# Products of the rwkv scan grouped by the number of weight rows instead of in turn

### What is the reference?

```python
def rwkv7_scan(r, w, k, v, a_vec, b_vec, state0, reverse):
    def step(S, inp):
        r_t, w_t, k_t, v_t, a_t, b_t = inp
        sa = jnp.einsum('bhij,bhj->bhi', S, a_t)
        S = S * w_t[:, :, None, :] + sa[..., None] * b_t[:, :, None, :] + v_t[..., None] * k_t[:, :, None, :]
        return S, jnp.einsum('bhij,bhj->bhi', S, r_t)
```

### What does the change do?

In rhs, the 8 products of L1161 of a bank come first and then the 8 of L1162. Since the second group adds to what the first left all over the bank, the bank is first written with zeros by `begin`, as the Y banks are, and all products add to it. The waits for the state (`state_ready`) and for the kept copy of AR (`kept`) move behind the first group of s = 0. In `y_without_u`, all 8 products with V as weights come first, then all 8 with S_mid, for s = 0 and then for s = 1. No product is left out.

```diff
-                pe.wait_ge(state_ready, n + 1)
-                pe.wait_ge(kept, n + 1)
+
+                def begin(out):
+                    nc.tensor.matmul(out[:], zeros[:], zeros[:, None, :].to_broadcast([P, 4, P]), start=True, stop=False)
+
                 for s in range(2):
                     half = slice(s * HD, (s + 1) * HD)
                     out = fill(("rhs", s))
+                    begin(out)
                     for p in range(PAIRS):
-                        at = slice(p * HD, (p + 1) * HD)
-                        nc.tensor.matmul(out[:, at], Mk[:, slot(p, s), 0, :], VT[:, p * P + s * HD:p * P + (s + 1) * HD], start=True, stop=False)
-                        ins = nc.tensor.matmul(out[:, at], AR_kept[half, p, 0, :], S_mid[half, p, :], start=False, stop=True)
+                        nc.tensor.matmul(out[:, p * HD:(p + 1) * HD], Mk[:, slot(p, s), 0, :], VT[:, p * P + s * HD:p * P + (s + 1) * HD],
+                                         start=False, stop=False)
+                    if s == 0:
+                        pe.wait_ge(state_ready, n + 1)
+                        pe.wait_ge(kept, n + 1)
+                    for p in range(PAIRS):
+                        ins = nc.tensor.matmul(out[:, p * HD:(p + 1) * HD], AR_kept[half, p, 0, :], S_mid[half, p, :], start=False,
+                                               stop=p == PAIRS - 1)
                     ins.then_inc(filled_act, 1)
...
                     for q in range(4):
                         p, at = 4 * h + q, slice(q * C, (q + 1) * C)
                         for s in range(2):
-                            half = slice(s * HD, (s + 1) * HD)
-                            nc.tensor.matmul(out[half, at], VT[:, p * P + s * HD:p * P + (s + 1) * HD], Mk[:, slot(p, s), 1, :],
+                            nc.tensor.matmul(out[s * HD:(s + 1) * HD, at], VT[:, p * P + s * HD:p * P + (s + 1) * HD], Mk[:, slot(p, s), 1, :],
                                              start=False, stop=False)
-                            nc.tensor.matmul(out[half, at], S_mid[half, p, :], AR_kept[half, p, 1, :], start=False, stop=False)
+                    for s in range(2):
+                        half = slice(s * HD, (s + 1) * HD)
+                        for q in range(4):
+                            nc.tensor.matmul(out[half, q * C:(q + 1) * C], S_mid[half, 4 * h + q, :], AR_kept[half, 4 * h + q, 1, :],
+                                             start=False, stop=False)
```

More of the change, by code:

```diff
@@ L1158, in body @@
                     out = fill(("rhs", s))
+                    begin(out)
                     for p in range(PAIRS):
-                        at = slice(p * HD, (p + 1) * HD)
-                        nc.tensor.matmul(out[:, at], Mk[:, slot(p, s), 0, :], VT[:, p * P + s * HD:p * P + (s + 1) * HD], start=True, stop=False)
-                        ins = nc.tensor.matmul(out[:, at], AR_kept[half, p, 0, :], S_mid[half, p, :], start=False, stop=True)
+                        nc.tensor.matmul(out[:, p * HD:(p + 1) * HD], Mk[:, slot(p, s), 0, :], VT[:, p * P + s * HD:p * P + (s + 1) * HD],
[6 more added lines that the diff above has]
+                                               stop=p == PAIRS - 1)
                     ins.then_inc(filled_act, 1)
-                def begin(out):
-                    nc.tensor.matmul(out[:], zeros[:], zeros[:, None, :].to_broadcast([P, 4, P]), start=True, stop=False)
                 def y_without_u(h):
```

### Where does the old version spend its time?

One profiled execution on the slowest core, in us unless ns is written; L12 is line 12 of the kernel. 1 busy time (PEld: TensorE's weight loads), 2 busy tenths in 40 slices (PEclk: granted clock), 3 DMA queues, 4 the chain that ended last, 5 costly groups with the idle time before them and its releaser, 6 DMA issues. The chain is left out here.

```text
span 6879.0 us, 80488 instructions
## 1 busy us (share of the span) xinstructions
PE 6061.1 (88%) x32312; PEld 4951.1 (72%) x32312; DVE 2778.5 (40%) x3717; ACT 1685.7 (25%) x1951; POOL 366.5 (5%) x426
## 2 busy tenths in 40 slices
PE   6798988699999999959664569999999999999997
PEld 1687855687788877837453458888888888888885
DVE  1333433443433444232579933333333333333333
ACT  0111225333332333222213312222222222222222
POOL 0000010000000000010003400000000000000000
PEclk8899999788887888769887789999999999999998
DMA  5222275100000000031204353333333333333332
GB/s 227 91 86 82 102 250 182 41 21 11 11 8 8 21 11 11 1 109 61 98 31 79 67 144 110 110 106 107 110 110 110 105 108 108 110 110 106 107 108 86
DMA packets 199453, 595.47 MB, mean 87 GB/s; under 512 B 16884, under 2 KB 121972, under 8 KB 146292
## 3 DMA queue, kind: packets, MB, share of 16 engines
q1 hardware_dynamic: 176160, 477.24, 21.2%
q0 software_dynamic: 22976, 115.63, 5.0%
q10 hardware_dynamic: 148, 0.10, 0.0%
HBM read 531.84 MB, written 61.09 MB: 86 GB/s over the span
## 5 line engine op out<-in xcount | busy, mean ns | idle before, releaser
L1798 PE MATMUL ex_u<-h_hi,ex_hi 128*128 128x512 f32 x2048 | 797.6, 389 | 52.5 <-DVE ex_lo L1752 52.5
L1798 PE MATMUL ex_u<-h_lo,ex_hi 128*128 128x512 f32 x2048 | 797.4, 389 | 0.0
L1798 PE MATMUL ex_u<-h_hi,ex_lo 128*128 128x512 f32 x2048 | 797.3, 389 | 0.0
L1798 PE MATMUL ex_v<-ex_w_hi,ex_hi 128*128 128x512 f32 x2048 | 796.7, 389 | 0.0
L1798 PE MATMUL ex_v<-ex_w_lo,ex_hi 128*128 128x512 f32 x2048 | 796.7, 389 | 0.0
L1798 PE MATMUL ex_v<-ex_w_hi,ex_lo 128*128 128x512 f32 x2048 | 796.7, 389 | 0.0
L1738 ACT ACTIVATE ex_hi<-ex_raw 128x2048 fp32r<-128x2048 f32 x256 | 490.3, 1915 | 1100.8 <-PE ex_v L1798 1100.3
L1752 DVE TENSOR_TENSOR ex_lo<-ex_raw,ex_hi 128x2048 fp32r<-128x2048 f32 x256 | 586.5, 2291 | 84.1 <-ACT ex_hi L1738 84.1
L1769 DVE TENSOR_TENSOR f<-f,ex_v 128x512 f32<-128x512 f32 x256 | 164.5, 684 | 843.1 <-PE ex_v L1798 843.1
L1798 PEld LDWEIGHTS ex_u<-h_hi,ex_hi 128*128 128x128 f32 x2048 | 384.9, 188 | 132.7 <-DVE ex_lo L1752 52.7
L1759 DVE TENSOR_TENSOR ex_w<-ex_act,ex_gates 128x512 f32<-128x512 f32 x128 | 88.7, 693 | 882.2 <-ACT ex_act L1743 882.2
(11 more groups left out here) (349 smaller groups left out, 9245.2 us busy)
## 6 DMA issues: line engine op xcount, KB each, us to landing
ex_raw<-in_peer_u SPq DMA_DIRECT2D x128, 1024.0 KB, 4.8
ex_raw<-in_peer_v SPq DMA_DIRECT2D x128, 1024.0 KB, 4.8
lru_late_w<-in_ada_late POOLq DMA_DIRECT2D x64, 1024.0 KB, 5.1
ada_w<-in_ada_w SPq DMA_DIRECT2D x8, 4096.0 KB, 20.8
gates_scratch<-rt_dense SPq DMA_DIRECT2D x4, 8192.0 KB, 38.9
ex_gates<-gates_scratch POOLq DMA_DIRECT2D x128, 256.0 KB, 3.0
pb_raw<-in_w_in SPq DMA_DIRECT2D x26, 1024.0 KB, 4.8
pl_raw<-in_w_in SPq DMA_DIRECT2D x18, 1024.0 KB, 4.8
```

What stands on the lines that cost most here:

```text
L1798: ins = nc.tensor.matmul(out, wt, x, start=first and n == 0, stop=last and n == 2)
```

### How fast was the old version?

| | before |
|---|---|
| median of 3 runs, us | 6884.99 (6883.69 to 6888.27) |
| profiled execution, span from first to last instruction, us | 6879.0 |
| PE busy in the span, us | 6061.1 (88%) |
| DVE, ACT, POOL busy, us | 2778.5, 1685.7, 366.5 |
| mean granted clock of PE | 0.902 |

### Faster or slower?

Run time went down by 2.7%.

| | before | with the change |
|---|---|---|
| median, us (4 runs each) | 6886.63 (6883.69 to 6897.67) | 6706.26 (6687.61 to 6719.92) |
| ratio | | 0.9734, 95% interval 0.9715 to 0.9752 |
| profiled execution: span, us | 6879.0 | 6718.3 (its own time: 6719.92) |
| the scan, first to last product into its banks, us | 1670.8 | 1485.8 |

The account below looks back on a forecast made before the run. The prediction held PE's instruction stream, slowed by alternating weight shapes and a low clock, to bound the scan's tails. Gains of 50 (rhs) + 90 (Y) - 4 + 50 (clock) = 186 us gave 6699 us, range 6625 to 6765.

Parts of the forecast that it names:

- What bounds the scan: At each chunk's end everything waits for PE, whose instruction stream sets the time; moved waits gain nothing, evictions cost about nothing.
- rhs at low clock: Grouped rhs products at half clock: a bank falls from 9.87 to 7.78 us, 50 us over 24 banks.
- Y at low clock: Grouped Y products at half clock: a bank's products fall from 9.87 to 4.23 us, 90 us over 16 banks.
- Y groups under 2 us each: Sign expected in the changed profile's timeline: each group of Y products takes less than 2 us.
- The clock: In the 8 latent chunks' tails, full clock returns earlier, gaining 6.3 us each, 50 us together.
- the 4 of the clock before: Deduction in rhs: some chunks' first products already ran at full clock, taking about 4 us from the gain.
- about the end of the first Y bank: Where full clock was assumed to return in latent chunks, because the new Y groups are dense with narrow weights.
- A clock that stays low to the end: Rival: the clock stays low to the end of the tail; gain 136 us, 6749 us, chance 0.20.
- one that hardly falls: Rival: alternation lowered the clock, so in the tails it hardly falls now; gain 313 us, 6572 us, chance 0.08.
- The serial rival: In second rhs and Y groups, products sharing a tile load, then stream, one after another; gain 139, 6746 us, chance 0.12.
- The sum: Whole kernel: 136 us from order at low clock plus 50 from the clock, 186 us off 6884.99, giving 6699 us.
- the span lacks some 6 us of the time: Whole kernel: profiled span 6879.0 against a median of 6884.99 us, so some 6 us were taken to lie around it.

Follow-up runs that it names:

- rhs grouped alone: rhs products grouped as in the change, Y's products as in the kernel before; 6814.15 us, ratio 0.9901 to the kernel before.
- rhs over both banks: The changed kernel, but both rhs banks get zeros and 128-row products first, then 64-row products alternate between banks; 6640.08 us, ratio 0.9649 to before.

### Why was the prediction right?

- **What bounds the scan.** Right. Everything waits for PE in the tails before and after; the moved waits and the evictions cost nothing, as the zeros in the last column of the groups show.
- **rhs at low clock.** Forecast 2.1 us a bank, measured 9.87 - 7.45 = 2.42. The groups were as forecast (3.44 us, and 3.61 with a change of shape); the zeros were put at 0.53 us, their price ahead of another shape, and cost 0.40 ahead of the same one; and of the two changes of shape counted only one shows, 0.17 us at the start of the second group, while the step back from 64 rows to the zeros costs nothing that is seen. These two terms, 0.13 and 0.20, are the whole error. That loading 128 weight columns sets the pace holds: 64 rows took as long as 128. Order alone gives 24 by 2.42 = 58 us, 50 were forecast.
- **Y at low clock.** Forecast 5.64 us a bank, measured 10.40 - 5.25 = 5.15; 16 banks make 82 us in place of 90. The term that was wrong is the pace of 64x64 weights in one tile. I bounded it by 0.103 and 0.138 a pass and took 0.11; the group took 2.81 us, where 2.17 were forecast with a change of shape, and the sign "Y groups under 2 us each" failed with it. In one tile a pass takes 0.213 us at low clock. The upper bound came from L1137, which streams 64 columns, and this group streams 128. The bound from above was none. The group came to 2.81 and not to 3.4 only because its two tiles overlapped for part of the time, which the forecast didn't have either; with the halves in turn it is 1.90. The first Y group went the other way, 1.90 where 2.06 were forecast, so a change of shape there costs less than the 0.41 taken from the alternation.
- **The clock.** The size was right and the place was wrong. Take order alone at 58 + 82 = 140 us from the 193 that the tails lost, and 53 are the clock's, 46 forecast (50 less the 4 of the clock before). That the sizes agree is luck, as the places show. I put them in U (26 us), the second Y bank (17) and L1198 (7), in latent chunks alone. They came in rhs (76 - 58 = 18 us, since in 6 of 12 chunks the clock stayed full into the first bank), Y (94 - 82 = 12), U (7, only 2 of 12 chunks at full clock), and the state's lines (16, where I had counted one line of three and no context chunk). The step that failed is "about the end of the first Y bank": the clock came back there in 2 of 8 latent chunks, and in the second Y bank in the other 6, so U, which was to give 26 us, gave 7.
- **The rivals.** A clock that stays low to the end, 6749, is out, and one that hardly falls, 6572, too; but tails at full clock from end to end do occur, in one context chunk of the second profile of the change and in two latent ones of rhs grouped alone. The serial rival asked for 4.3 us in the second rhs group, and it took 3.61. In Y it asked for 3.4, and 2.81 was found. Within one tile its price a pass, 0.11 + 0.103 = 0.213, is exactly what the records show, but its reason isn't borne out: at full clock the 64x64 products of the last level, which stream 64 columns (L1137), start 0.058 us apart in one tile, and those of Y, which stream 128, 0.109. The 64 columns more cost 0.051, so by proportion the stream alone accounts for 0.051 of the 0.058 and an estimate of 0.007 is left for a load. It is the streaming of 128 columns in one tile that is slower than I took it. The Trainium skill, TensorE: Matmul & The Clock Gate, section "Part 3: Packing small matmuls — row/col tiling", has the weight load overlap only with a matmul of another row group. Overlap across row groups is seen here, in rhs over both banks, where 32 passes of two row groups took as long as 16 of one. That there is none within a row group is not borne out: in the second rhs group one row group alone kept 0.21 us a pass, the pace of 128-row weights, with nothing added for the stream.
- **The sum.** 6699 forecast; 6706.26 and, measured again, 6699.58. The order's terms were off by +8 and -8 and the clock's by +7 while it came in other places, so that the sum is this close is partly luck; the kernel alone varies by more, 32 us, from one execution to the next. What bounds the scan, and that the alternation is what costs, was right for its reasons. That the span lacks some 6 us of the time was wrong as well: the profiled execution of the change took 1.6 us more than its span.

What stays open is what lowers the clock at the end of the last level and in rhs. It isn't alternation as such, since Y in turn kept it at 1.00, and it isn't idle time: PE was busy without a gap for the 30 us ahead of the fall in the four chunks that follow. In these, of the 12 in the profile of the change, the clock was low before the first product of rhs, and in four chunks of the profile before as well, so the rhs products can't have lowered it there. One of them, the last level's last group of products, and the clock before the fall and within that group:

```profile
1605.25 1.75 PE L1086 MATMUL rw_bank<-rw_Tt,rw_X 64*64 64x64 f32 x14
1606.94 0.61 PE L1093 MATMUL rw_bank<-rw_zeros 128*128 128x512 bf16 x1
```

```profile
1575.00:1605.00 30.00, 30.00 (x272) 28.64 (x270) 15.75 (x21) 19.40 (x29) 0.00 (x0) 1.00 0.01 2
1605.10:1606.60 1.50, 1.50 (x15) 1.38 (x15) 1.50 (x2) 0.38 (x1) 0.00 (x0) 0.50 0.00 0
```

What in the last level or ahead of it does it, no run here separates.

### What carries over to other kernels?

Read PE's timeline from start to start and divide by the records: 0.617 us where 0.43 and 0.2 were possible showed at once, in a stretch whose busy share was 100%. Order products so that shapes don't alternate, and within a shape let neighbours lie in different tiles of the array (other weight rows, other output rows, other banks): here, at low clock, the second step took 45 us more from rhs (12 pairs by 14.91 - 11.19) after the 58 of the first. Where the granted clock moves between its levels, take out of a comparison what the clock did before giving the rest to the edit; one execution can differ from the next by more than the edit is worth.

### What did the runs show of the hardware that was not expected?

- A change between 128-row and 64-row weights costs about 0.19 us a product beside rhs at low clock and 0.14 at full, and 15.67 against 14.91 us for a pair of banks puts it at 0.19 each in groups of four as well.
- Products with 64 weight rows on the two row halves, into two banks, overlap completely: 32 passes in 3.61 us against 16 in 3.61. Those in two 64x64 tiles with 128 columns, in turn: 1.90 us against 2.81 at low clock and 1.02 against 1.51 at full, where the 2.81 and 1.51 already hold a partial overlap of the two tiles.
- In one tile, passes with 64x64 weights start 0.109 us apart at full clock with 128 streamed columns (0.213 at low) and 0.058 with 64, so the streamed columns can set the pace where there are only 64 weight columns to load.
- The clock can fall while PE has no gap at all: in 4 of 12 chunks it did so in the last level, before the first rhs product.
- 34 us of useless dense products ahead of U cost no time: U was at full clock in 10 of 12 chunks, against 2 and 4 in the profiles of the change.
